# PEER expert loop: the diagonal weight tile made on VectorE, two rows behind the dot, in place of ScalarE

## The chip, the cores and the metric

One core of one Trainium2 chip runs the whole program. The metric is the device time of one execution in microseconds, smaller being better. Times in this text are microseconds unless marked ns. TensorE (PE) multiplies matrices, with its weight load shown apart as PEld; VectorE is DVE, ScalarE is ACT, GpSimd is POOL, SyncE is SP.

## The reference, cut to what matters

The program is a two-layer decoder trunk (256 tokens, width 1024). Each layer has a token mixer and then a retrieval step over 16384 single-neuron experts. Only the latter is touched by the change:

```python
# per token: 8 heads, 16 experts each, indices idx and softmax weights wts already chosen
def block(args):                      # 128 tokens at a time
    xb, ib, wb = args
    u_sel = u_tab[ib]
    act = gelu(einsum('thkd,td->thk', u_sel, xb), approximate=False)
    return einsum('thk,thkd->td', act * wb, v_tab[ib])
```

For each token, 8 x 16 = 128 rows of two tables are fetched. The dot product of the token with the u row goes through gelu, is multiplied with the softmax weight, and scales the v row, which is summed over the 128 rows.

## The kernel before, in words

The tokens are two blocks of 128, one token on each partition. The u and v tables stand side by side in memory, so that one gather fetches 2048 floats for each of 128 tokens, 1 MB in all. In this text that is a "row": one of 16 ranks (TOPK) of one of 8 heads (EH). A block has 128 rows, a layer has two blocks, and the program has two layers: 512 rows.

Every engine has its own instruction stream, and semaphores are all that orders them. In the step `("experts", b)` each engine runs a loop over the heads (`Fori`), with 16 rows written out in its body:

- GpSimd (line 487) gathers row i into slot i % 8 of a ring of 8 slots (RING), as soon as `row_used` says that the row eight before it is done with. Every eight rows it copies eight indices to `stage` (line 484). In block 0 the slots 6 and 7 are held back until the last projection step before the experts is done.
- VectorE (line 1212) waits for the gather, and takes the product with `h` and its sum over 1024 elements into `dots[:, i]`. The operation is recorded as CUSTOM_DVE_ANT_0 and is followed by a short DVE_READ_ACCUMULATOR2_ANT. After each row it does one piece of the top-16 selection for the head that comes two heads later (`select_head`, lines 1039 to 1098). Many of its operations are linked: each waits for the one before. In block 1, head 6 carries the layer norm of block 0 in place of a selection, and head 7 carries nothing. So 14 heads of each layer carry a selection. Near the end of a selection VectorE waits for an exp that ScalarE makes (line 904, read at line 1096).
- ScalarE copies 16 softmax weights of the head to `wst` (line 888), and for each row computes gelu (line 894), multiplies it with the weight into `gw` (line 897), and multiplies the 128x128 identity with `gw` into `diag[:, i % 4]` (line 900).
- TensorE (line 569) multiplies `diag` with the two halves of the v row and adds into the PSUM tile `acc`. Each f32 matmul is recorded as two, so a row shows as four. Its end raises `row_used`, for which GpSimd and the maker of `diag` wait (`row_used` starts at 8).

After block b's rows VectorE reads `acc` in the step `("ln2", b)` (line 1179), before it starts block b + 1. After block 1 it goes on to a layer norm, on which the next layer, or the output, depends. At the end of layer 0's experts GpSimd also makes four pieces of split weights for the next layer (line 446).

## Time and profile before

| | us |
|---|---|
| median of 3 executions (2198.63 to 2202.82) | 2198.73 |
| the profiled execution's own time | 2198.63 |
| its span in the profile | 2196.8 |
| TensorE busy | 1835.7 |
| VectorE busy | 1296.4 |
| GpSimd busy | 1228.2 |
| ScalarE busy | 1026.3 |
| gathers of expert rows: 512, moving 542 MB | |
| bytes read from memory over the span | 654 MB |

"Busy" is the sum of an engine's own instructions. It is an average over stages with different limits, and has to be read by stage. The span begins and ends with the profiled work, and the device time lies 1.8 us around it. In the timeline each row has the start, the duration, engine, line, operation, the tiles written and read, and in square brackets how long the engine was idle before and what it waited for ("issue": nothing that the profile shows). Runs of like instructions are merged into one row with their count, and the duration is then that of the whole run.

### The profile page before, as it was taken

How to read it: one execution, taken by the hardware profiler on the slowest of the kernel's cores; microseconds unless marked ns; L12 is line 12 of the kernel's file. 1: busy time of each engine (PE TensorE's matmuls, PEld its weight loads, DVE VectorE, ACT ScalarE, POOL GpSimd, SP SyncE). 2: the span in 40 equal slices, each digit the busy share in tenths (PEclk: the TensorE clock that was granted, in tenths of full speed). 3: DMA queues.
4: the chain of work that ended last, by engine and by line, in shares of the span. 5: the costliest groups of instructions: out<-in, count | busy, mean ns of one | idle time of the engine just before them, and what ended most of it. 6: DMA issues, size and time to landing. Idle time of an engine off the chain costs nothing. (4 is left out here: it accounts for less than half of the span.)

```text
span 2196.8 us, 29162 instructions
## 1 busy us (share of the span) xinstructions
PE 1835.7 (84%) x7040; PEld 1082.0 (49%) x7040; DVE 1296.4 (59%) x3194; ACT 1026.3 (47%) x2321; POOL 1228.2 (56%) x796
## 2 busy tenths in 40 slices
PE   8899998977877777788788999989888777788776
PEld 7787776942222222223287877768422322222222
DVE  3663034567777777776545621335777777777764
ACT  4553454445454454444346434444444545444443
POOL 5552665735555556565655536656366565565663
PEclk9999999989999999999999999999899999999999
DMA  7320443689999999999743214436699999999996
GB/s 261 111 85 31 152 143 125 216 339 427 428 428 427 427 426 428 428 427 427 333 135 116 77 48 152 146 125 244 270 427 428 427 428 428 426 427 427 428 427 294
DMA packets 105488, 656.29 MB, mean 299 GB/s; under 512 B 11712, under 2 KB 11840, under 8 KB 39232
## 3 DMA queue, kind: packets, MB, share of 16 engines
q0 software_dynamic: 74592, 542.36, 58.8%
q1 hardware_dynamic: 30816, 112.91, 15.3%
q8 instruction: 45, 0.74, 0.1%
q14 instruction: 35, 0.29, 0.0%
HBM read 654.17 MB, written 1.05 MB: 298 GB/s over the span
## 5 line engine op out<-in xcount | busy, mean ns | idle before, releaser
L569 PE MATMUL acc<-arena 128*128 128x512 f32 x1536 | 760.4, 625 | 231.0 <-ACT arena L900 228.5
L487 POOL DMA_INDIRECT arena<-experts_dram,stage x384 | 535.7, 1395 | 338.0 <-PE acc L569 235.1
L446 POOL TENSOR_TENSOR raw_r<-raw,w_hi 128x1024 fp32r<-128x1024 f32 x192 | 472.2, 2488 | 286.9 <-ACT w_hi L836 286.7
L1212 DVE CUSTOM_DVE_ANT_0 arena<-arena,h 128x1024 f32<-128x1024 f32 x384 | 477.5, 1244 | 252.2 <-DMA arena<-experts_dram,stage 169.1
L569 PEld LDWEIGHTS acc<-arena 128*128 128x128 f32 x1536 | 272.5, 193 | 709.2 <-issue 709.0
L894 ACT ACTIVATE gel<-dots 128x1 f32<-128x1 f32 x512 | 103.1, 201 | 521.2 <-DVE dots L1212 520.5
L569 PE MATMUL acc<-hidden,arena 128*128 128x512 f32 x512 | 246.1, 614 | 26.2 <-ACT arena L900 24.4
L836 ACT ACTIVATE w_hi<-raw 128x1024 fp32r<-128x1024 f32 x200 | 203.2, 1053 | 132.0 <-DMA raw<-weights_dram 104.9
L487 POOL DMA_INDIRECT hidden<-experts_dram,stage x128 | 163.6, 1279 | 152.2 <-PE acc L569 97.9
L900 ACT ACTIVATE arena<-cst,gw 128x128 f32<-128x128 f32 x512 | 205.6, 402 | 88.2 <-ACT gw L897 39.2
L1212 DVE CUSTOM_DVE_ANT_0 hidden<-hidden,h 128x1024 f32<-128x1024 f32 x128 | 156.8, 1227 | 64.7 <-issue 37.5
L524 PE MATMUL psum<-w_hi,hidden_r 128*128 128x512 f32 x416 | 167.4, 402 | 24.4 <-DVE raw_r L1123 12.1
L569 PEld LDWEIGHTS acc<-hidden,arena 128*128 128x128 f32 x512 | 96.2, 197 | 178.1 <-issue 178.1
L897 ACT ACTIVATE gw<-gel,wst 128x1 f32<-128x1 f32 x512 | 150.7, 294 | 47.5 <-ACT gel L894 0.4
L524 PE MATMUL psum<-hidden_r,w_hi 128*128 128x256 f32 x576 | 165.7, 288 | 2.1 <-POOL raw_r L446 2.1
L526 PE MATMUL psum<-w_hi,hidden_r 128*128 128x512 f32 x416 | 164.9, 396 | 0.0
L525 PE MATMUL psum<-raw_r,hidden_r 128*128 128x512 f32 x416 | 164.6, 396 | 0.0
L526 PE MATMUL psum<-hidden_r,raw_r 128*128 128x256 f32 x576 | 163.6, 284 | 0.0
L525 PE MATMUL psum<-hidden_r,w_hi 128*128 128x256 f32 x576 | 163.6, 284 | 0.0
L524 PEld LDWEIGHTS psum<-hidden_r,w_hi 128*128 128x128 f32 x576 | 111.4, 193 | 3.7 <-issue 3.3
L525 PEld LDWEIGHTS psum<-hidden_r,w_hi 128*128 128x128 f32 x576 | 111.2, 193 | 0.5 <-issue 0.5
L526 PEld LDWEIGHTS psum<-hidden_r,raw_r 128*128 128x128 f32 x576 | 111.2, 193 | 0.0
(249 smaller groups left out, 2139.9 us busy)
## 6 DMA issues: line engine op xcount, KB each, us to landing
raw<-weights_dram SPq DMA_DIRECT2D x208, 512.0 KB, 3.5
arena<-experts_dram,stage POOLq DMA_INDIRECT x384, 13.8
lnr<-lnrows_dram POOLq DMA_DIRECT2D x4, 1024.0 KB, 6.1
hidden<-experts_dram,stage POOLq DMA_INDIRECT x128, 13.7
cst<-consts_dram SPq DMA_DIRECT2D x1, 1640.0 KB, 15.1
par<-params_dram POOLq DMA_DIRECT2D x2, 616.0 KB, 10.4
h<-x_dram SPq DMA_DIRECT2D x2, 512.0 KB, 5.4
out_dram<-h SPq DMA_DIRECT2D x2, 512.0 KB, 5.3
```

The costliest lines, as they stand in the source:

```text
L446: nc.gpsimd.tensor_tensor(w_lo[:, s, :], raw[:, s, :], w_hi[:, n % HIS, :].bitcast(F32), ALU.subtract).then_inc(w_lo_ready, 1)
L487: nc.gpsimd.indirect_dma_start(slots[i % RING][:, :], None, experts[:, :], bass.IndirectOffsetOnAxis(stage[:, i:i + 1], 0)).then_inc(slot_ ...
L524: mm(dst, left[0], right[0], start=start, stop=False)
L525: mm(dst, left[0], right[1], start=False, stop=False)
L526: return mm(dst, left[1], right[0], start=False, stop=stop)
L569: last = mm(acc[:, c * 512:(c + 1) * 512], diag[:, i % 4, :], slots[i % RING][:, D + c * 512:D + (c + 1) * 512], start=False, stop=ends)
L836: AC(w_hi[:, n % HIS, :], raw[:, raw_slot(L, piece), :], ACT.Copy).then_inc(w_hi_ready, 1)
L894: AC(gel[:, i:i + 1], dots[:, i:i + 1], ACT.Gelu).then_inc(dot_used, 1)
L897: link(AC(gw[:, i:i + 1], gel[:, i:i + 1], ACT.Copy, scale=wst[:, i:i + 1]), r if looped else None)
L900: AC(diag[:, i % 4, :], ident, ACT.Copy, scale=gw[:, i:i + 1]).then_inc(diag_ready, 1)
L1212: nc.vector.tensor_tensor_reduce(slots[s][:, 0:D], slots[s][:, 0:D], h[:, b, :], 1.0, 0.0, ALU.mult, ALU.add, dots[:, i:i + 1]).then_inc(d ...
```

## The change

ScalarE keeps the gelu and the exp. The staging copy of the 16 weights, and the making of `diag`, move to VectorE. There one operation takes the identity times `gel` times `wst`, so the tile `gw` is gone. In VectorE's order the diag of row j stands behind the dot of row j + 2 and the selection piece after that; at a head's end the diags of rows 14 and 15 follow without a dot between, ahead of the rest of the selection. The semaphore `dot_used` is gone, and `gelu_ready` counts gelus.

```diff
--- before.py
+++ after.py
@@ -74,7 +74,6 @@
 RANKS = EH * TOPK
 AHEAD = 2
 SELECT_LINKS = 20
-ROW_LINKS = TOPK
 
 
 def steps():
@@ -270,7 +269,7 @@
         idxu = sb("idxu", NB * RANKS, U32)
         stage = sb("stage", 16, U32)
         wts = sb("wts", NB * RANKS)
-        wst, dots, gel, gw = sb("wst", 16), sb("dots", 16), sb("gel", 16), sb("gw", 16)
+        wst, dots, gel = sb("wst", 16), sb("dots", 16), sb("gel", 16)
         tsum, trec = sb("tsum", 1), sb("trec", 1)
 
         smallT = at(6656, T)
@@ -340,7 +339,7 @@
         top_ready, texp_ready, idx_ready = (sem(n) for n in ("top_ready", "texp_ready", "idx_ready"))
         slot_in = [sem(f"slot_in{i}") for i in range(RING)]
         idx_staged, wts_staged = sem("idx_staged"), sem("wts_staged")
-        dot_ready, dot_used, diag_ready, row_used = (sem(n) for n in ("dot_ready", "dot_used", "diag_ready", "row_used"))
+        dot_ready, gelu_ready, diag_ready, row_used = (sem(n) for n in ("dot_ready", "gelu_ready", "diag_ready", "row_used"))
         acc_filled, acc_drained, base_ready = sem("acc_filled"), sem("acc_drained"), sem("base_ready")
 
         def place(L, step):
@@ -815,13 +814,11 @@
             AC = nc.scalar.activation
             links = [0]
 
-            def link(ins, r=None):
+            def link(ins):
 
                 links[0] += 1
                 ins.then_inc(act_step, 1)
-                act.wait_ge(act_step, links[0] if r is None else r * ROW_LINKS + links[0])
-                if r is not None:
-                    act.nop(nofuse=True)
+                act.wait_ge(act_step, links[0])
 
             def inv_sqrt(dst, src, tmp, ready):
                 link(AC(tmp, src, ACT.Ln))
@@ -835,7 +832,6 @@
                     act.wait_ge(*used(m // len(SPLIT_PIECES), SPLIT_PIECES[m % len(SPLIT_PIECES)]))
                 AC(w_hi[:, n % HIS, :], raw[:, raw_slot(L, piece), :], ACT.Copy).then_inc(w_hi_ready, 1)
 
-            act.sem_inc(dot_used, TOPK)
             for L in range(DEPTH):
                 for step in STEPS:
                     kind = step[0]
@@ -880,24 +876,11 @@
                         n0 = (L * NB + step[1]) * RANKS
                         g0 = (L * NB + step[1]) * EH
 
-                        b = step[1]
-
-                        def head(r, beside, looped=True):
-                            act.wait_ge(idx_ready, r + (g0 + 1))
-                            act.nop(nofuse=True)
-                            AC(wst[:, :], wts[:, bass.ds(r * TOPK + b * RANKS, TOPK)], ACT.Copy).then_inc(wts_staged, 1)
-                            act.wait_ge(wts_staged, r + (g0 + 1))
-                            act.nop(nofuse=True)
+                        def head(r, beside):
                             for i in range(TOPK):
                                 act.wait_ge(dot_ready, r * TOPK + (n0 + i + 1))
                                 act.nop(nofuse=True)
-                                AC(gel[:, i:i + 1], dots[:, i:i + 1], ACT.Gelu).then_inc(dot_used, 1)
-                                act.wait_ge(dot_used, r * TOPK + (n0 + i + 1 + TOPK))
-                                act.nop(nofuse=True)
-                                link(AC(gw[:, i:i + 1], gel[:, i:i + 1], ACT.Copy, scale=wst[:, i:i + 1]), r if looped else None)
-                                act.wait_ge(row_used, r * TOPK + (n0 + i + RING - 3))
-                                act.nop(nofuse=True)
-                                AC(diag[:, i % 4, :], ident, ACT.Copy, scale=gw[:, i:i + 1]).then_inc(diag_ready, 1)
+                                AC(gel[:, i:i + 1], dots[:, i:i + 1], ACT.Gelu).then_inc(gelu_ready, 1)
                                 if i == 12 and beside == "select":
                                     act.wait_ge(top_ready, r + (g0 + AHEAD + 1))
                                     act.nop(nofuse=True)
@@ -909,10 +892,9 @@
                         turns = EH - AHEAD if step[1] else EH
                         with act.Fori(0, turns) as r:
                             head(r, "select")
-                        links[0] += ROW_LINKS * (turns - 1)
-                        if b:
-                            head(EH - 2, "norm", False)
-                            head(EH - 1, None, False)
+                        if step[1]:
+                            head(EH - 2, "norm")
+                            head(EH - 1, None)
                         continue
                     ps = bank(L, step)
                     bk, use = place(L, step)
@@ -1199,18 +1181,30 @@
 
                         def head(r, beside, looped):
 
+                            dve.wait_ge(diag_ready, r * TOPK + (n0 + 1))
+                            dve.wait_ge(idx_ready, r + (g0 + 1))
+                            dve.nop(nofuse=True)
+                            CP(wst[:, :], wts[:, bass.ds(r * TOPK + b * RANKS, TOPK)]).then_inc(wts_staged, 1)
                             choose = iter(())
                             if beside == "select":
                                 choose = select_head(L, r + (b * EH + AHEAD), r if looped else None)
                             elif beside == "norm":
                                 choose = norm(base[:, 0, :], 0, L * 4 + 3, h2_ready)
-                            for i in range(TOPK):
-                                s = i % RING
-                                dve.wait_ge(dot_used, r * TOPK + (n0 + i + 1))
-                                dve.wait_ge(slot_in[s], r * 32 + (n0 // RING + i // RING + 1) * 16)
-                                dve.nop(nofuse=True)
-                                nc.vector.tensor_tensor_reduce(slots[s][:, 0:D], slots[s][:, 0:D], h[:, b, :], 1.0, 0.0, ALU.mult, ALU.add, dots[:, i:i + 1]).then_inc(dot_ready, 1)
-                                next(choose, None)
+                            for i in range(TOPK + 2):
+                                if i < TOPK:
+                                    s = i % RING
+                                    dve.wait_ge(slot_in[s], r * 32 + (n0 // RING + i // RING + 1) * 16)
+                                    dve.nop(nofuse=True)
+                                    nc.vector.tensor_tensor_reduce(slots[s][:, 0:D], slots[s][:, 0:D], h[:, b, :], 1.0, 0.0, ALU.mult, ALU.add, dots[:, i:i + 1]).then_inc(dot_ready, 1)
+                                    next(choose, None)
+                                if i >= 2:
+                                    j = i - 2
+                                    if j == 0:
+                                        dve.wait_ge(wts_staged, r + (g0 + 1))
+                                    dve.wait_ge(gelu_ready, r * TOPK + (n0 + j + 1))
+                                    dve.wait_ge(row_used, r * TOPK + (n0 + j + RING - 3))
+                                    dve.nop(nofuse=True)
+                                    TS(diag[:, j % 4, :], ident, gel[:, j:j + 1], wst[:, j:j + 1], ALU.mult, ALU.mult).then_inc(diag_ready, 1)
                             for _ in choose:
                                 pass
```

## Rows read from the trace of the kernel before

**Rows 1.** The page: span, busy time, DMA share in 40 slices, two costly groups.

```profile
span 2196.8 us, 29162 instructions
...
PE 1835.7 (84%) x7040; PEld 1082.0 (49%) x7040; DVE 1296.4 (59%) x3194; ACT 1026.3 (47%) x2321; POOL 1228.2 (56%) x796
...
DMA  7320443689999999999743214436699999999996
...
L900 ACT ACTIVATE arena<-cst,gw 128x128 f32<-128x128 f32 x512 | 205.6, 402 | 88.2 <-ACT gw L897 39.2
...
L897 ACT ACTIVATE gw<-gel,wst 128x1 f32<-128x1 f32 x512 | 150.7, 294 | 47.5 <-ACT gel L894 0.4
```

**Rows 2.** Busy time by stretch in layer 0's expert steps (clock, DMA share, GB/s last).

```profile
520.00:770.00 250.00, 197.00 (x408) 73.02 (x406) 182.32 (x518) 125.26 (x342) 142.67 (x116) 0.98 1.01 427
770.00:800.00 30.00, 23.84 (x51) 9.01 (x52) 21.25 (x69) 15.47 (x44) 13.73 (x13) 1.00 1.01 427
```

**Rows 3.** Gathers of line 487, window 840 to 1000: issue to landing.

```profile
DMA to landing us min/median/max: 11.3/13.8/14.2
```

**Rows 4.** The same line, window 430 to 520: issue to landing.

```profile
DMA to landing us min/median/max: 5.6/11.9/17.7
```

**Rows 5.** VectorE's timeline in the first head of layer 0's experts.

```profile
463.28 1.23 DVE L1212 CUSTOM_DVE_ANT_0 arena<-arena,h 128x1024 f32<-128x1024 f32 x1
...
469.78 1.23 DVE L1212 CUSTOM_DVE_ANT_0 arena<-arena,h 128x1024 f32<-128x1024 f32 x1 [0.31 <-ACT gel L894]
...
482.21 1.23 DVE L1212 CUSTOM_DVE_ANT_0 arena<-arena,h 128x1024 f32<-128x1024 f32 x1 [0.31 <-ACT gel L894]
...
484.74 1.23 DVE L1212 CUSTOM_DVE_ANT_0 arena<-arena,h 128x1024 f32<-128x1024 f32 x1 [0.65 <-DMA arena<-experts_dram,stage]
...
494.07 0.17 DVE L1096 TENSOR_REDUCE tsum<-arena 128x1 f32<-128x16 f32 x1 [0.33 <-ACT arena L904]
...
494.93 1.23 DVE L1212 CUSTOM_DVE_ANT_0 hidden<-hidden,h 128x1024 f32<-128x1024 f32 x1
```

**Rows 6.** VectorE groups by shape, window 470 to 1080.

```profile
L1098 DVE TENSOR_SCALAR wts<-arena,trec 128x16 f32 x14 | 3.3, 234 | 2.5 <-DVE trec L1097 2.5
...
L1110 DVE TENSOR_SCALAR arena<-arena,mv,rstd 128x1024 f32<-128x1024 f32 x1 | 0.8, 812 | 1.8 <-ACT rstd L828 1.8
```

**Rows 7.** The copy of line 1041, window 440 to 1074 (ns min/median/max).

```profile
L1041 DVE COPY arena<-arena x14: 287/289/292, 464.4 to 974.0; 128x256 f32 x14
```

**Rows 8.** All engines' timeline at the same start: TensorE and GpSimd.

```profile
467.23 13.35 PE L569 MATMUL acc<-arena 128*128 128x512 f32 x24 [4.34 <-ACT arena L900]
...
471.19 0.19 POOL L484 COPY stage<-idxu 128x8 uint32 x1 [7.12 <-PE acc L569]
...
472.15 1.64 POOL L487 DMA_INDIRECT arena<-experts_dram,stage  x1 [0.77 <-POOL stage L484]
```

**Rows 9.** Timeline where layer 0 goes from block 0 to block 1.

```profile
772.14 1.23 DVE L1212 CUSTOM_DVE_ANT_0 hidden<-hidden,h 128x1024 f32<-128x1024 f32 x1 [0.88 <-issue]
...
777.14 1.28 DVE L1179 TENSOR_TENSOR arena<-arena,acc 128x512 f32<-128x512 f32 x2 [3.77 <-issue]
...
778.86 1.23 DVE L1212 CUSTOM_DVE_ANT_0 arena<-arena,h 128x1024 f32<-128x1024 f32 x1 [0.43 <-DVE arena L1179]
...
781.53 1.96 PE L569 MATMUL acc<-arena 128*128 128x512 f32 x4 [1.06 <-ACT arena L900]
...
785.33 0.97 POOL L487 DMA_INDIRECT arena<-experts_dram,stage  x1 [0.77 <-POOL stage L484]
```

**Rows 10.** Timeline at the end of layer 0's experts.

```profile
1075.21 12.47 POOL L446 TENSOR_TENSOR raw_r<-raw,w_hi 128x1024 fp32r<-128x1024 f32 x4
...
1082.13 3.35 DVE L1212 CUSTOM_DVE_ANT_0 arena<-arena,h 128x1024 f32<-128x1024 f32 x1
...
1095.60 1.29 DVE L1179 TENSOR_TENSOR arena<-arena,acc 128x512 f32<-128x512 f32 x2 [4.53 <-issue]
```

**Rows 11.** Timeline at the end of layer 1's experts.

```profile
2180.99 1.23 DVE L1212 CUSTOM_DVE_ANT_0 hidden<-hidden,h 128x1024 f32<-128x1024 f32 x1 [1.19 <-issue]
...
2183.57 1.95 PE L569 MATMUL acc<-hidden,arena 128*128 128x512 f32 x4 [0.47 <-ACT arena L900]
...
2185.62 1.28 DVE L1179 TENSOR_TENSOR arena<-arena,acc 128x512 f32<-128x512 f32 x2 [3.39 <-issue]
```

## The prediction

> **What bounds the kernel now.** I read the page first, for where the time lies; then busy time by stretch, for the two long expert steps; then the landing times of the gathers; then the timeline at the places where an expert step starts, changes block and ends. The reader should see this. Two plateaus of DMA at nine tenths or more fill about 30 of 40 slices [rows 1]. Inside them the transfer engines are full (share 1.01, 427 GB/s), and they stay full where block 0 gives way to block 1, while VectorE has 182 of 250 us and TensorE 197 of 250 [rows 2]. One gather brings 128 x 2048 f32 = 1.049 MB, so a row takes 1.049/427 = 2.456 us and a head of 16 rows 39.3 us. 256 rows a layer make 629 us, 1257 us of the span. In the steady state a gather lands 13.8 us after its issue [rows 3], because it queues behind others; with the queue nearly empty it took 5.6 us [rows 4]. The ring has 8 slots, 19.6 us: 13.8 in flight and 5.8 from landing to the next issue. This is the spare time on which the change draws. ScalarE's chain gelu, scale, diag is not a bound.
>
> **The change, part by part.** *Taken from ScalarE*: 512 scalings (151 us) and 512 diag products (206 us) [rows 1], and the staging copy. All of it lay beside transfers, so it is worth nothing by itself.
>
> *Added to VectorE's time.* What VectorE needs for one head when it never waits can be read at the start of the step, where eight rows have already landed. Dots of rows 0 to 8 start at 463.28 and 482.21, 18.93 us; rows 8 to 14 take 494.93 - 482.21 = 12.72, of which 0.34 is wait for a gather (0.65 less the usual 0.31) and 0.33 the wait for ScalarE's exp [rows 5]; rows 14 and 15 are 1.23 each. That is 33.8 us, or 33.4 without the exp wait, which I expect to vanish as ScalarE reaches that exp without the scaling and the product ahead of it, 0.29 + 0.40 us earlier [rows 1]. Now the diag product, one source 128x128, two scalars: a 128x16 of that kind takes 234 ns and a 128x1024 takes 812 ns [rows 6], 0.573 ns an element, so 234 + 112 x 0.573 = 298 ns. Its waits should be met before it is reached; the 0.31 us gap that follows a linked operation then stands before the diag and not before the dot, and the dot at 494.93, with two waits of its own, followed a 0.23 us operation with no idle time [rows 5]. So I take 0.30 us a row, 4.8 a head, plus 0.5 for the new staging copy with its wait and 0.2 for more register work: 38.9 us a head against 39.3. Lower bound 0.21 a row (the result overlaps the next operation by the 0.08 of the reads), 37.5 us; upper bound 0.61 (the gap of 0.31 paid a second time), 43.9 us, which is over the transfers' 39.3. I take the low side because the dot at 494.93 is the nearest case of an operation behind waits already met. The cover is thin: 0.4 us in 39.3.
>
> A page of the Trainium skill speaks against this change. First the row: in the same loop the copy of line 1041, one source in SBUF, took 287 to 292 ns in all 14 cases [rows 7], though GpSimd was issuing gathers beside it. The skill (SBUF — State Buffer, section SBUF: two separate sides) says that such a two-port operation and GpSimd's writing of descriptors shut each other out for a whole instruction. By the row the sum needs no term; by the rule it is the lock rival below.
>
> *The lag of two rows.* diag(i) now stands behind dot(i+2) and a piece of the selection. In the steady state this lengthens landing-to-issue by 2 x 2.456 us plus a dot, less ScalarE's scaling and product: about 5.8 + 4.5 = 10 us, leaving 9 in flight, more than 5.6. So the plateaus stay full. The lag is paid where the transfers are empty or TensorE is waited for:
>
> - Start of each layer's experts. Dot 0 started at 463.28 and dot 3 at 469.78 [rows 5]; TensorE began row 0 at 467.23 and the ninth gather was issued at 472.15 [rows 8]. Now diag 0 stands where dot 3 stood, plus 0.4 for the staging copy, 0.3 for itself and 0.1 to TensorE: 470.6, 3.4 us later. Transfers had run dry there, so 3.4 us is lost; twice, 6.8.
> - Block 0 to block 1. The last dot started at 772.14, VectorE could read the sum at 777.14, dot 0 followed at 778.86, TensorE's row 0 at 781.53, the ninth gather at 785.33 [rows 9]. After the last dot (1.23) come two diags that are ready, the third 0.3 later, and TensorE still has rows 13, 14, 15 to do at 1.95 us, instead of one: 1.23 + 0.4 + 5.85 = 7.5 us in place of 5.0, so VectorE's wait ends 2.5 us later. Then row 0's diag comes 0.5 + 6.5 + 0.3 + 0.1 = 7.4 us after dot 0 instead of 2.7: 4.7 later. The ninth gather is issued at 785.33 + 7.2 = 792.5 and lands at 798.1 with the 5.6 of [rows 4]; a full queue would have landed it at 772.14 + 9 x 2.456 = 794.2. Loss 3.9 us, twice, 7.8. The skill (DMA: Bandwidth & Descriptors, Anatomy of one DMA) fits a gather at 2.0 us plus size over 436 GB/s, an estimate of 4.4 us here, by which this loss would be 2.7.
> - End of layer 0's experts. GpSimd's four splits (12.47 us from 1075.21) slow the dots to 3.35 us, and the sum is read at 1095.60 [rows 10]. The last gather is issued some 4 us later, so the splits start 4 us later and meet more of the last rows, and three rows are left for TensorE: 3 to 6.3 us, I take 5.
> - End of layer 1's experts. Last dot 2180.99, one row of TensorE from 2183.57, sum read at 2185.62 [rows 11]. Now 1.23 + 0.4 + 3 x 1.95 = 7.5 us after the dot starts instead of 4.6: 2.8. Both ends are on the path, as layer norm follows.
>
> Sum: 6.8 + 7.8 + 5 + 2.8 = 22.4 us. The profiled execution took 2198.63 us (span 2196.8), 0.1 under the median 2198.73, so 2198.6 + 22.4 = 2221.0.
>
> **The rivals.** *VectorE becomes the bound.* If a diag costs 0.45 us (gap partly paid), a head takes 33.4 + 7.2 + 0.7 = 41.3, 2.0 over the transfers, in 28 heads with a selection: 56 us, of which little adds to the 22, about 2270; at 0.61 it is 4.6 x 28 = 129, 2350. It decides from 0.33 us a row. For it: VectorE has only 5.5 us a head to spare. Against it: the dot without a gap.
> *The lock.* Each diag waits for a gather being issued, or holds one up: GpSimd is busy 0.57 of the time [rows 2] and an issue takes 0.97 to 1.64 us [rows 8, 9], so at most 0.55 to 0.93 us a row, of which I take 0.5: 8 a head, 7.6 over, 28 heads, 213 us, 2430. Against it: the copy that never stretched.
> *No change.* The transfers lose nothing, the landing times stretch no further than the ring allows, and the ends cost their 5 us less what ScalarE's shorter queue gives: 2199 to 2203. For it: three fifths of a gather's 13.8 us is queueing. Against: row 8 is issued late where nothing is queued.
> *Faster.* With fewer gathers in flight each is served faster: if the period fell from 2.456 to 2.40 us (437 GB/s) over some 480 rows, 27 us would come back and the result be 2194. It decides from 1.9% of rate. For it: nothing but that the queue would be shorter; against: rate 427 in both stretches, with different queues.
> *Less than I sum.* The block change is absorbed and layer 0's end costs the low 3: about 13 us, 2211. I count this into the forecast's own case.
>
> **How the numbers follow.** Forecast's case (2206 to 2245) 0.66, VectorE the bound 0.20, lock 0.04, no change 0.06, faster 0.04. A measurement here tells 0.2%, 4.4 us, from no change. Faster 0.05, same 0.07, slower 0.88 (a little moved to the small sides, as the ends could hide). Range: low 2206; high to 2275, the middle price of the VectorE case. Outside lie no change, faster, the lock and the dearest fifth of the VectorE case, 0.18. The likeliest case alone would be 2206 to 2245.
>
> **What the changed profile would show.** Diags on VectorE near 0.30 us, 512 of them; the exp wait gone; landing median near 9 us instead of 13.8; DMA share still 1.0 inside the plateaus but a hole of about 4 us after each block change, and the ninth gather 3.4 us later at each start; after each last dot three rows on TensorE. If VectorE is idle for less than 0.3 us a head while DMA falls under 0.98 throughout, it is the bound and I am wrong by the price of a diag. If diags show 0.5 us or more, or stretched copies, it is the lock. If the holes are absent, the lag was covered.

## The result and the profile after

The changed kernel took 2239.11 us (median of 4, 2237.63 to 2242.73), the kernel before 2200.34 on the same chip (median of 4, 2198.63 to 2202.82): ratio 1.0178, 95% interval 1.0160 to 1.0196, slower by 38.8 us. On another chip it took 2239.18 (5 runs) beside 2203.98 (23 runs): 1.0165 [1.0150, 1.0179]. I forecast 2221 in a range of 2206 to 2275. The direction was right, the loss lies where I looked for it, and the time is in the range; but the loss is 1.6 to 1.7 times what I summed, as two terms of the sum were too small and a third loss was not in it.

The page after, with the rows that answer to [rows 1]; the diag product is now a group of VectorE:

```profile
span 2237.3 us, 27307 instructions
...
PE 1852.7 (83%) x7040; PEld 1095.2 (49%) x7040; DVE 1455.1 (65%) x3738; ACT 647.9 (29%) x1249; POOL 1168.8 (52%) x796
...
DMA  7321443689999999999633214447699999999996
...
L1207 DVE TENSOR_SCALAR arena<-cst,gel,wst 128x128 f32<-128x128 f32 x512 | 184.7, 368 | 91.9 <-ACT gel L883 22.6
```

ScalarE fell by 378 us of busy time and VectorE rose by 159. Neither says anything of the end. Busy time by stretch in layer 0's experts (us, then busy time of PE, PEld, DVE, ACT, POOL, granted clock, DMA share, GB/s), against [rows 2]:

```profile
520.00:770.00 250.00, 197.57 (x407) 73.35 (x405) 210.61 (x634) 45.07 (x126) 139.33 (x114) 0.97 1.01 426
770.00:800.00 30.00, 20.38 (x41) 8.08 (x42) 21.77 (x57) 8.71 (x17) 10.81 (x11) 0.91 0.98 415
```

The plateau of block 0 is as full as before (426 against 427 GB/s), with VectorE at 211 of 250 us. The gathers of line 486 from issue to landing, first in the window 840 to 1000 [rows 3], then in 430 to 520 [rows 4]:

```profile
DMA to landing us min/median/max: 7.1/8.9/10.3
```

```profile
DMA to landing us min/median/max: 5.4/8.6/17.2
```

The median fell from 13.8 to 8.9 us in the first of them: the lag takes 4.9 us from the time that a gather may queue. The price of a diag, from its own rows and from the first head's timeline, and the copy that answers to [rows 7] (ns min/median/max, first and last start):

```profile
L1207 DVE TENSOR_SCALAR arena<-cst,gel,wst x512: 333/346/589, 474.6 to 2220.7; 128x128 f32<-128x128 f32 x171
```

```profile
468.29 1.23 DVE L1198 CUSTOM_DVE_ANT_0 arena<-arena,h 128x1024 f32<-128x1024 f32 x1
...
474.61 0.35 DVE L1207 TENSOR_SCALAR arena<-cst,gel,wst 128x128 f32<-128x128 f32 x1 [0.33 <-DVE arena L1034]
474.88 1.22 DVE L1198 CUSTOM_DVE_ANT_0 arena<-arena,h 128x1024 f32<-128x1024 f32 x1
```

```profile
L1023 DVE COPY arena<-arena x14: 288/290/293, 469.4 to 988.0; 128x256 f32 x14
```

A diag is recorded at 0.35 us, but the next dot starts 0.27 us after it, with no idle time (474.88 - 474.61): a row costs VectorE 0.27, a little under my 0.30. The dot-to-dot time of the first head, eight of whose rows had landed, is 38.0 us (468.29 to 506.32).

The change of block in layer 0, all engines, against [rows 9]:

```profile
780.04 1.23 DVE L1198 CUSTOM_DVE_ANT_0 hidden<-hidden,h 128x1024 f32<-128x1024 f32 x1 [0.22 <-DMA hidden<-experts_dram,stage]
...
787.48 1.29 DVE L1161 TENSOR_TENSOR arena<-arena,acc 128x512 f32<-128x512 f32 x2 [5.19 <-PE acc L568]
...
789.48 1.23 DVE L1198 CUSTOM_DVE_ANT_0 arena<-arena,h 128x1024 f32<-128x1024 f32 x1
...
795.80 0.35 DVE L1207 TENSOR_SCALAR arena<-cst,gel,wst 128x128 f32<-128x128 f32 x1 [0.33 <-DVE arena L1034]
...
796.29 8.02 PE L568 MATMUL acc<-arena 128*128 128x512 f32 x12 [5.49 <-DVE arena L1207]
...
797.28 0.33 PEld L568 LDWEIGHTS acc<-arena 128*128 128x128 f32 x1 [0.52 <-issue]
...
798.13 0.33 PEld L568 LDWEIGHTS acc<-arena 128*128 128x128 f32 x1 [0.52 <-issue]
...
800.25 0.19 POOL L483 COPY stage<-idxu 128x8 uint32 x1 [11.05 <-PE acc L568]
...
801.21 0.96 POOL L486 DMA_INDIRECT arena<-experts_dram,stage  x1 [0.77 <-POOL stage L483]
```

The sum is read 7.4 us after the last dot, the first diag comes 6.3 us after dot 0, and the ninth gather is issued 21.2 us after the last dot (13.2 before). TensorE had been idle 5.5 us. Its row 0 starts at 796.29, but GpSimd may stage only at 800.25. The row's four matmuls end at 800.04 in the trace, so it took 3.75 us instead of the 1.95 of [rows 9]. Its matmuls start 0.85 us apart, as the weight loads do here (797.28, 798.13), where at the full clock it is 0.43. The hole in the transfers that follows shows by stretch:

```profile
780.00:800.00 20.00, 13.07 (x27) 5.30 (x26) 13.03 (x37) 5.11 (x10) 5.09 (x6) 0.87 0.97 410
800.00:820.00 20.00, 16.74 (x35) 6.03 (x34) 16.59 (x52) 1.42 (x7) 8.89 (x11) 0.96 0.85 329
```

Against 427 GB/s that is (17 + 98)/427 x 20 = 5.4 us without transfer; in layer 1 the like window, 1910 to 1930, has 297 GB/s, 6.1 us. The granted clock of 0.87 is a mean over 20 us; for 790 to 800 it is 0.74. With starts twice as far apart, row 0 ran at the lower level, 1.2 GHz.

The end of layer 0's experts, against [rows 10]:

```profile
1093.48 10.78 DVE L1198 CUSTOM_DVE_ANT_0 arena<-arena,h 128x1024 f32<-128x1024 f32 x1 [0.93 <-DMA arena<-experts_dram,stage]
...
1093.94 9.22 POOL L445 TENSOR_TENSOR raw_r<-raw,w_hi 128x1024 fp32r<-128x1024 f32 x4
...
1104.67 10.86 PE L568 MATMUL acc<-arena 128*128 128x512 f32 x20 [10.02 <-DVE arena L1207]
...
1119.06 1.29 DVE L1161 TENSOR_TENSOR arena<-arena,acc 128x512 f32<-128x512 f32 x2 [6.52 <-PE acc L568]
```

One dot took 10.78 us and lay over all four splits of GpSimd (9.22 us). TensorE waited 10.0 us and then worked off five rows in one run (20 matmuls). The end of layer 1's experts, against [rows 11], is as forecast, 7.1 us from the last dot to the sum:

```profile
2219.05 1.23 DVE L1198 CUSTOM_DVE_ANT_0 hidden<-hidden,h 128x1024 f32<-128x1024 f32 x1 [0.93 <-DMA hidden<-experts_dram,stage]
...
2226.18 1.28 DVE L1161 TENSOR_TENSOR arena<-arena,acc 128x512 f32<-128x512 f32 x2 [5.11 <-PE acc L568]
```

**Where the time went.** I cut each expert step by its first dots, last dots and reads of the sum, all from VectorE's timeline. A stretch is given as before's time, then what is added. The last column, "outside", is the rest of the span: all stages that the change does not touch.

| us | block 0 first to last dot | to block 1's first dot | block 1 first to last dot | to the sum | experts in all | outside |
|---|---|---|---|---|---|---|
| before, layer 0 / 1 | 308.9 / 308.3 | 6.7 / 6.7 | 311.0 / 310.4 | 5.8 / 4.6 | 1262.3 | 934.5 |
| after | +2.9 / +4.3 | +2.7 / +2.8 | +8.2 / +5.7 | +4.7 / +2.5 | +33.8 | +6.7 |
| after, second profile | +2.8 / +4.3 | +2.7 / +2.8 | +5.7 / +6.2 | +4.3 / +2.5 | +31.4 | +11.3 |
| before, second profile | +0.3 / -0.1 | +1.7 / 0 | -2.2 / 0 | 0 / 0 | -0.3 | +9.1 |

The kernel before shows a surplus outside too when profiled again, so it belongs to the execution and not to the change. The first profile of before is simply a short one: each of the 13 profiles taken after it, of whatever kernel, has 4 to 14 us more outside. Against the median of before on the other chip, 2203.98, the change loses 35.2 us, close to the 31 to 34 of its expert steps.

### The profile page after: what moved, and what is told of

Read it like the earlier page. It is cut to its first block, busy times and chain, and to the rows that moved or that the text cites. A ratio compares the mean times of both kernels' runs of the same rounds, so it can differ in the third digit from the quotient of the medians.

```text
span 2237.3 us, 27307 instructions
## 1 busy us (share of the span) xinstructions
PE 1852.7 (83%) x7040; PEld 1095.2 (49%) x7040; DVE 1455.1 (65%) x3738; ACT 647.9 (29%) x1249; POOL 1168.8 (52%) x796
## 4 chain that ended last, share of the span: by engine, by line
PE 38%; DMA 25%; DVE 18%; issue 13%; ACT 4%; POOL 1%; DVEq 1%; POOLq 0%; ACTq 0%; SPq 0%
DMA arena<-experts_dram,stage 22%; PE acc L568 10%; PE psum L523 6%; PE psum L525 6%; PE psum L524 6%; DVE arena L1198 4%; DVE arena L1233 3%; DMA hidden<-experts_dram,stage 1%; DVE arena L1207 1%; ACT w_hi L833 1%; DVE arena L1068 1%; DVE arena L1070 1%; DMA raw<-weights_dram 1%; DVE arena L1072 1%; PE psum L684 1%
## 5 line engine op out<-in xcount | busy, mean ns | idle before, releaser
L568 PE MATMUL acc<-arena 128*128 128x512 f32 x1536 | 774.2, 640 | 246.7 <-DVE arena L1207 245.1
L486 POOL DMA_INDIRECT arena<-experts_dram,stage x384 | 498.9, 1299 | 337.6 <-PE acc L568 256.8
L568 PEld LDWEIGHTS acc<-arena 128*128 128x128 f32 x1536 | 284.4, 201 | 737.0 <-issue 737.0
L568 PE MATMUL acc<-hidden,arena 128*128 128x512 f32 x512 | 240.7, 603 | 34.7 <-DVE arena L1207 32.8
L1207 DVE TENSOR_SCALAR arena<-cst,gel,wst 128x128 f32<-128x128 f32 x512 | 184.7, 368 | 91.9 <-ACT gel L883 22.6
L486 POOL DMA_INDIRECT hidden<-experts_dram,stage x128 | 158.9, 1242 | 127.2 <-PE acc L568 59.8
L1198 DVE CUSTOM_DVE_ANT_0 hidden<-hidden,h 128x1024 f32<-128x1024 f32 x128 | 156.2, 1221 | 16.9 <-DMA hidden<-experts_dram,stage 16.8
L483 POOL COPY stage<-idxu 128x8 uint32 x64 | 17.9, 279 | 180.6 <-PE acc L568 176.3
## 6 DMA issues: line engine op xcount, KB each, us to landing
cst<-consts_dram SPq DMA_DIRECT2D x1, 1640.0 KB, 15.6
```

The source lines that it names most:

```text
L486: nc.gpsimd.indirect_dma_start(slots[i % RING][:, :], None, experts[:, :], bass.IndirectOffsetOnAxis(stage[:, i:i + 1], 0)).then_inc(slot_ ...
L568: last = mm(acc[:, c * 512:(c + 1) * 512], diag[:, i % 4, :], slots[i % RING][:, D + c * 512:D + (c + 1) * 512], start=False, stop=ends)
L1198: nc.vector.tensor_tensor_reduce(slots[s][:, 0:D], slots[s][:, 0:D], h[:, b, :], 1.0, 0.0, ALU.mult, ALU.add, dots[:, i:i + 1]).then_inc(d ...
L1207: TS(diag[:, j % 4, :], ident, gel[:, j:j + 1], wst[:, j:j + 1], ALU.mult, ALU.mult).then_inc(diag_ready, 1)
```

## The experiments

A ratio is to the kernel before on the same chip, with its 95% interval. "Experts" is the change of both expert steps against the first profile of before, as in the table. The first three move the lag.

**Experiment 1: the product on VectorE, right behind its own dot.**

```diff
-                            for i in range(TOPK + 2):
+                            for i in range(TOPK + 0):
...
-                                if i >= 2:
-                                    j = i - 2
+                                if i >= 0:
+                                    j = i - 0
```

> The changed kernel with the diag of row i straight behind row i's own selection piece, no lag. If the lag of two rows is the cost, this gives back nearly all of the 39 us: 2196 to 2206 us, with block-change waits of VectorE near 5.0 us again (7.4 in the changed kernel). If the work moved to VectorE is the cost (0.26 us a row measured, less the exp wait), it stays at 2230 to 2240 us, and more where VectorE waits for the gelu.

Measured: 2241.21 us, 1.0156 [1.0119, 1.0193]; experts +35.0. The stretch 520 to 770, and VectorE's first wait in it (us in total, times, longest):

```profile
520.00:770.00 250.00, 197.54 (x395) 69.21 (x393) 201.95 (x624) 44.46 (x123) 137.24 (x111) 0.97 1.00 415
```

```profile
DVE arena L1207 <- ACT gel L883: 23.5, 42, 1.0
```

No wait for a gather is left in this window: VectorE, held up by the gelu, is the bound, and a head takes 40.6 us. The ends are cheap, with 4.3 us from block 0's last dot to its sum. So the lag buys full plateaus and costs the ends, and both prices are about the same.

**Experiment 2: the product one row behind.**

```diff
-                            for i in range(TOPK + 2):
+                            for i in range(TOPK + 1):
...
-                                if i >= 2:
-                                    j = i - 2
+                                if i >= 1:
+                                    j = i - 1
```

> The changed kernel with a lag of one row. Lag theory: about half of the 39 us, 2212 to 2225 us; the wait after a block's last dot about 6 us. Load theory: as the changed kernel, 2235 to 2242 us. If the loss is a threshold (the ring's spare time used up only by the second row) it lies near 2205 us.

Measured: 2221.6 us, 1.0062 [1.0035, 1.0089]; experts +13.1: +1.9/+1.0, +1.2/+1.1, +3.7/+0.8, +2.7/+0.8 in the table's columns. The same two views:

```profile
520.00:770.00 250.00, 194.47 (x408) 70.57 (x408) 212.19 (x637) 45.07 (x126) 146.74 (x115) 1.00 1.01 427
```

```profile
DVE arena L1207 <- ACT gel L883: 6.9, 27, 0.3
```

One row is enough to fill the plateau. What the second row of lag adds is paid at every start, block change and end; it is most of the change's loss.

**Experiment 3: the kernel before, with ScalarE's product two rows behind.** The work stays where it was; only the lag is added.

```diff
-                            for i in range(TOPK):
+                            for i in range(TOPK + 2):
+                                if i < TOPK:
...
-                                act.wait_ge(row_used, r * TOPK + (n0 + i + RING - 3))
-                                AC(diag[:, i % 4, :], ident, ACT.Copy, scale=gw[:, i:i + 1]).then_inc(diag_ready, 1)
+                                if i >= 2:
+                                    j = i - 2
+                                    act.wait_ge(row_used, r * TOPK + (n0 + j + RING - 3))
+                                    AC(diag[:, j % 4, :], ident, ACT.Copy, scale=gw[:, j:j + 1]).then_inc(diag_ready, 1)
```

> The kernel before, ScalarE keeping all its work, only its diag made two rows behind. Lag theory: slower by 25 to 40 us (a little less than the changed kernel, since no selection piece stands between), 2225 to 2240. Load theory: within 5 us of before, 2195 to 2205.

Measured: 2259.72 us, 1.0242 [1.0201, 1.0283]; experts +57.8. The lag alone, with VectorE's load unchanged, loses more than the whole change. It loses in the plateaus too, where ScalarE's exp and its two table loads stand ahead of diags that are already late:

```profile
861.92 1.28 ACT L907 ACT_TABLE_LOAD   x1
...
863.45 1.28 ACT L895 ACT_TABLE_LOAD   x1
```

```profile
880.00:920.00 40.00, 32.54 (x63) 11.75 (x61) 27.31 (x79) 16.26 (x49) 20.67 (x18) 0.91 1.00 404
```

On VectorE the diags do not queue behind these loads, which is how I read the 24 us between the two kernels' expert steps; I did not test it by itself.

**Experiment 4: the kernel before, with a spare product on VectorE after each row.** Nobody reads it. It measures VectorE's load by itself.

```diff
+                                dve.wait_ge(spare_done, r * TOPK + (n0 + i + 1))
+                                dve.nop(nofuse=True)
+                                TS(spare, ident, cst[:, C_ONES:C_ONES + 1], cst[:, C_ONES + 1:C_ONES + 2], ALU.mult, ALU.mult).then_inc(spare_done, 1)
```

> The kernel before, with 512 extra 128x128 products of identity and two scalars on VectorE, one after each row's selection piece, into a tile that nobody reads. Lag theory: VectorE has room, 0 to 5 us slower, 2199 to 2206. Load theory: 30 us or more slower, 2230 up.

Measured: 2208.19 us, 1.0013 [0.9995, 1.0030], which is what the kernel before shows beside itself (experiment 8). First the stretch, then the last rows of layer 0:

```profile
520.00:770.00 250.00, 197.66 (x410) 72.72 (x409) 212.70 (x616) 124.91 (x343) 137.00 (x117) 0.98 1.01 427
```

```profile
1077.83 9.22 POOL L448 TENSOR_TENSOR raw_r<-raw,w_hi 128x1024 fp32r<-128x1024 f32 x4
1078.22 9.92 DVE L1215 CUSTOM_DVE_ANT_0 arena<-arena,h 128x1024 f32<-128x1024 f32 x1 [0.97 <-issue]
```

VectorE is at 213 of 250 us and the transfers stay full. In its one profile the experts are +6.4: +2.0 behind block 0's last dot in layer 0, where the second profile of before has +1.7, and +3.2 behind block 1's. There one dot of 9.92 us lies over all four of GpSimd's splits, much as in the changed kernel, though here no product lags. So the lag is not what makes the long dot. The times of 10 runs show no loss: the load of the moved work costs at most 0.3%, the upper end of the interval, and nothing that can be told from noise. The rival in which VectorE becomes the bound falls for the change as it stands; experiment 1 shows that it holds without the lag.

**Experiment 5: each product placed by hand.** The lag is one or two rows only where the selection piece or a table load delays the gelu.

```diff
-                            for i in range(TOPK + 2):
+                            for i in range(TOPK):
...
-                                if i >= 2:
-                                    j = i - 2
+                                for j in {6: (), 7: (6,), 8: (7,), 9: (8, 9), 14: (), 15: (14, 15)}.get(i, (i,)):
```

> The changed kernel, each diag placed after its own selection piece where that piece is long enough to cover the gelu (rows 0 to 5 and 8 to 13) and one row later where it is short (rows 6, 7, 14). If lag and waiting for the gelu are the two costs and the moved work itself costs the 3 us of the load run, this is 2200 to 2212 us on the chip of the last call (before 2205). If one more cost of moving the diag to VectorE exists, it stays near the lag-one kernel, 2218 to 2225.

Measured: 2219.73 us, 1.0078 [1.0060, 1.0096]; experts +14.1. It is no better than a lag of one (the intervals overlap) and misses the gain that I expected.

```profile
DVE arena L1206 <- ACT gel L883: 16.9, 32, 1.0
```

VectorE still waits 16.9 us in the 250 for gelus: up to 0.93 us (at 579.37 in the timeline) and 1.04 (at 586.52), each behind a table load of 1.28 us, and about 0.27 us elsewhere. The spare time of a head is too small for them.

**Experiment 6: the changed kernel, TensorE kept busy.** Six additions of zero stand ahead of a block's first row, to undo the slow first row at the block change.

```diff
+                        for c in range(6):
+                            mm(acc[:, c % 2 * 512:(c % 2 + 1) * 512], zero, cst[:, 0:512], start=False, stop=False)
```

> The changed kernel with six more additions of zero on TensorE ahead of each block's first row, filling the 5.5 us idle time after the block change. If the lower granted clock behind that idle time is what the forecast missed, the first rows take 1.95 us again instead of about 3.9 and the time falls by 4 to 8 us against the changed kernel (2239 to 2244 on such chips). If the clock is no cost, it is unchanged within 2 us, or a little slower where the additions run into the first row.

Measured: 2234.89 us, 1.0142 [1.0123, 1.0161]. TensorE's timeline at the block change, and the stretch of the hole:

```profile
791.89 5.31 PE L563 MATMUL acc<-cst 128*128 128x512 f32 x12
797.54 1.95 PE L570 MATMUL acc<-arena 128*128 128x512 f32 x4 [0.34 <-DVE arena L1209]
```

```profile
800.00:820.00 20.00, 15.47 (x33) 5.33 (x33) 16.90 (x57) 1.62 (x8) 11.30 (x10) 1.00 0.91 349
```

Row 0 takes 1.95 us again at full clock, and the ninth gather is issued 20.2 us after the last dot instead of 21.2. Layer 0's hole is 3.7 us, (427 - 349)/427 x 20, instead of 5.4 (5.1 in the changed kernel's second profile). In layer 1 the ninth gather also comes a microsecond earlier, but the window 1910 to 1930 still has only 309 GB/s, 5.5 us against 6.1. So TensorE's clock was 1.4 to 1.7 us of the one hole and about half a microsecond of the other. But experts stayed at +33.2 against +33.8, because block 0, with the starts, cost +3.6/+5.5 instead of +2.9/+4.3. The ninth gather came earlier there too (10.9 and 10.0 us after dot 0 instead of 11.7), so why the stretch grew is open. The 4 us by which this run is shorter lie outside the expert steps, where executions vary; I do not credit them to the edit.

**Experiment 7: the changed kernel, GpSimd's splits held back until the layer's experts are summed.**

```diff
                     if kind == "ln2" and step[1] == 1 and L + 1 < DEPTH:
+                        pool.wait_ge(acc_filled, NB * (L + 1))
                         for piece in first_group(L + 1):
```

> The changed kernel with GpSimd's four splits at the end of layer 0's experts started only when the last row is summed. If their meeting with the last dots and diags is the 4.7 us between the growth of that wait (10.4 us) and layer 1's (7.1), the time falls by 3 to 6 us against the changed kernel. If the splits are needed early by the next layer, it is unchanged or slower.

Measured: 2233.11 us, 1.0130 [1.0112, 1.0148]. In layer 0, block 1 with its end goes from +12.9 (+10.0 in the second profile) to +2.0: the splits beside the last dots cost 8 to 11 us. Part of it comes back. The layer norm behind the sum now runs beside the splits, here against the same two operations of the changed kernel:

```profile
1115.19 2.68 DVE L1093 TENSOR_SCALAR arena<-arena,mv,rstd 128x1024 f32<-128x1024 f32 x1 [1.79 <-ACT rstd L826]
1117.90 3.24 DVE L1095 TENSOR_TENSOR arena<-arena,lnr 128x1024 f32<-128x1024 f32 x1
```

```profile
1123.89 0.81 DVE L1092 TENSOR_SCALAR arena<-arena,mv,rstd 128x1024 f32<-128x1024 f32 x1 [1.79 <-ACT rstd L825]
1124.73 1.23 DVE L1094 TENSOR_TENSOR arena<-arena,lnr 128x1024 f32<-128x1024 f32 x1
```

That is 3.9 us longer, on the path. From the sum to layer 1's first dot it is 468.5 us, against 461.7 and 464.8 in the two profiles of the changed kernel. How much of the total comes back is less sure than that: this stretch varies by itself, with 460.0 and 463.7 us in the two profiles of the kernel before.

**Experiment 8: the kernel before once more**, unchanged.

> The kernel before itself, for a second profile and for the spread. Theory that 5 to 7 us of the difference between the two first profiles lie outside the expert steps and are the run's own: its first dot starts later than 463.3, by 1 to 6 us, and the ratio is 1.000 within 0.002. Theory that they belong to the change: the first dot is at 463.3 again.

Measured: 2207.77 us (2199.61 to 2215.35, 12 runs), 1.0015 [0.9999, 1.0030]. The first dot of its profile, which answers to the 463.28 of [rows 5]:

```profile
468.65 1.23 DVE L1212 CUSTOM_DVE_ANT_0 arena<-arena,h 128x1024 f32<-128x1024 f32 x1
```

It starts 5.4 us later than in the first profile, as late as in the changed kernel, while the expert steps agree within 0.3 us. So half a dozen microseconds between two spans say nothing here; the two expert steps do.

**Experiment 9: the changed kernel once more**, unchanged, on one chip with the next three.

> The changed kernel once more, beside the next three on one chip. If the loss of the change is its own and not the chip's, 1.015 to 1.020 of before, 2236 to 2243 us, first dot to sum read of the two expert steps some 320 us each as in its first profile (318.9 and 329.6 in layer 0, 320.1 and 323.3 in layer 1). If the 6.7 us by which the stretches outside the experts were longer in the first profile belong to that execution, the milestones outside the experts move by several us here while those inside stay within 2.

Measured: 2239.18 us, 1.0165 [1.0150, 1.0179]; experts +31.4, outside +11.3. The loss is the change's own. The long dot is there again (1092.38, 10.79 us), so it was no accident of one execution.

**Experiment 10: the changed kernel with both repairs**, those of experiments 6 and 7.

```diff
+                        for c in range(6):
+                            mm(acc[:, c % 2 * 512:(c % 2 + 1) * 512], zero, cst[:, 0:512], start=False, stop=False)
...
+                        pool.wait_ge(acc_filled, NB * (L + 1))
```

> The changed kernel with both repairs: six zero additions on TensorE ahead of a block's first row, and GpSimd's splits held back until layer 0's experts are summed. If the two costs lie at different places (TensorE's low clock after its idle time at a block's start; the splits beside the last dots of layer 0), the gains add: 4 + 6 = 10 us less than the changed kernel on the same chip, about 2229. If the splits only move their cost behind the sum and the zero additions gain nothing that a fuller queue would not give, 0 to 3 us less.

Measured: 2234.16 us, 1.0141 [1.0124, 1.0158], 5.0 us less than experiment 9, not the 10 of the sum of gains; the intervals overlap. Experts are +24.2 against +31.4, but 3.7 us come back between the layers (468.5 against 464.8). Even with both, the lag's +24 stays.

**Experiment 11: the kernel before, only the splits held back**, by the line of experiment 7.

> The kernel before with nothing but GpSimd's splits held back until layer 0's experts are summed. If the gain seen with the change comes from its lag (three rows stand open beside the splits), before gains little: its last dots wait less, 0 to 4 us less, 2195 to 2199 at before's usual 2199, ratio 0.998 to 1.0. If the splits cost the same with either placement of the product, it gains the 6 us that the changed kernel gained, ratio 0.997. If the work moved behind the sum is then waited for at the next layer's start, it is up to 10 us slower, 1.004.

Measured: 2207.55 us, 1.0016 [1.0003, 1.0029]. Experts -1.3, with 4.6 us from the last dot to the sum instead of 5.8. Between the layers it is 468.3 us against 463.7 in before's second profile. In the kernel before there was little to win: the splits overlapped four dots at 2.1 to 3.4 us each [rows 10], with one row open behind them.

**Experiment 12: the kernel before, splits held back and TensorE kept busy**, four zero additions at each layer's start.

```diff
+                        for c in range(0 if b else 4):
+                            mm(acc[:, c % 2 * 512:(c % 2 + 1) * 512], zero, cst[:, 0:512], start=False, stop=False)
```

> The kernel before with the splits held back and four zero additions on TensorE ahead of each layer's first row: a try to beat both kernels. Before's first row at 467.23 came after a wait of 4.3 us and its clock was not lowered at the block change, so the additions should give at most 2 us a layer; with the late splits 2192 to 2199, ratio 0.996 to 1.0. If the first dots set the start in any case, it is the same as the run with late splits alone.

Measured: 2200.99 us, 0.9992 [0.9980, 1.0004]. Experts -6.8 in its profile, of it -2.1/-1.2 in block 0 of the two layers. Its median is the lowest of the experiments, and its ratio 0.0024 under experiment 11 on the same chip, but against the kernel before the interval includes 1: no version was shown to beat it. The gain in block 0 has a visible cause. In the kernel before, row 0 of each layer's experts took 3.75 us in the trace, after 4.3 us of idle time [rows 8]; here it takes 1.95, and the ninth gather is issued 7.1 us after dot 0 instead of 8.9. Two more readings: between the layers it is 463.8 us here, although the same two operations of the layer norm take 2.68 and 3.24 us, so the longer 468.3 of experiment 11 is not all due to the splits. And experiment 10 is 33.2 us slower than this one on the same chip. With both repairs in both kernels (here the additions stand at the layers' starts alone), the change costs as much as without.

## Why the prediction was right in its kind and too small in its size

**Right.** The plateau of block 0 stays full, and what ScalarE was relieved of is worth nothing by itself. A diag costs VectorE 0.27 us (0.30 forecast), the first head takes 38.0 us where I had VectorE's work at 38.9, and the wait for the exp is gone. Landing fell to 8.9 us (9 forecast); some of that agreement is luck, as the terms that I named, 2 x 2.456 + 1.23 - 0.29 - 0.40, give 5.5 us for the lag and not the 4.5 that I wrote, and so 8 in flight. The rate inside the plateaus stayed at 426 to 427 GB/s with 8.9 us in flight as with 13.8, so the rival "faster" fell. The ordering of the rivals held: the load alone costs nothing that can be measured (experiment 4), and the lag alone costs at least as much as the change (experiment 3).

**The starts**, 3.4 us each: the stretch to block 0's last dot grew by 2.9 and 4.3, and the ninth gather is issued 11.7 us after dot 0 instead of 8.9. Right.

**The end of layer 1**, 2.8 us: measured +2.5. Right.

**The block changes**, "Loss 3.9 us, twice, 7.8": this term was too small; the holes are 5.4 and 6.1 us. Up to dot 0 the steps held (the sum is read 2.4 and 2.5 us later; 2.5 forecast). Two things failed behind it.

- I priced TensorE's row 0 at its usual 1.95 us, though my own step left TensorE idle for 5.5 us before it. It took 3.75, at the lower level of 1.2 GHz, and the ninth gather was issued 21.2 us after the last dot instead of 20.4. The start of the experts in the kernel before already showed this price: 3.75 us for row 0 after 4.3 us of idle time. With a full clock (experiment 6) the holes are 3.7 and 5.5 us, so in layer 1 the clock is the smaller part.
- I priced the lateness of the ninth gather alone. By the trace's landing times it comes 3.5 us (layer 0) and 4.1 us (layer 1) later than one row behind the gather before it, which is near my 3.9. But the queue is still thin then: the next one lands 3.5 us behind it and the one after that 2.8 (3.6 and 2.7 in layer 1), instead of 2.45. These add 1.4 us to each hole.

**"So the plateaus stay full"** holds for block 0 but not for all of block 1. With 8.9 us in flight instead of 13.8, a late issue shows. In layer 1 two issues lie 5.5 us apart (2114.11 and 2119.59 in GpSimd's timeline), and behind them the rate falls for a while:

```profile
2115.00:2125.00 10.00, 8.86 (x19) 2.90 (x17) 8.25 (x25) 1.01 (x5) 5.57 (x5) 1.00 1.01 393
```

In the kernel before the same gather is issued 5.0 us behind the one before it (2079.57), and its transfers stay full. The heads concerned take 40.5 and 42.2 us, against 39.2 and 40.5 before: +3.0, in no term of my sum. Block 1 of layer 1 is +5.7 and +6.2 in the two profiles; what lies in it beside the block change's hole are these heads. What makes those two issues late I did not test.

**The end of layer 0**, "3 to 6.3 us, I take 5": this term failed most. The kind was right (the splits meet more of the last rows), but I spread their cost at 3.35 us a dot, as in [rows 10]. The trace shows one dot of 10.78 us over all four splits, and TensorE idle for 10.0 us with a backlog of rows behind it. The price can be read from the runs with the splits held back. From block 0's last dot to the sum of block 1, layer 0 takes 328.2 us in experiment 7 and 321.9 in experiment 11, which is the change without the splits: +6.3, beside the 3.9 + 2.8 that I had for a block change and a plain end. With the splits in their place it is +15.6 and +12.7 over the kernel before. So the splits add 6 to 9 us to the loss, where I had 5 - 2.8 = 2.2. In experiment 7 itself they are worth 8 to 11 us within the step, and some of that comes back in the layer norm.

What decides between one long dot and four short waits stays open. It is not the lag, as experiment 4 has the long dot too.

A page of the Trainium skill bears on this (SBUF — State Buffer, section SBUF: two separate sides): VectorE and GpSimd share a pair of ports, which an operation of VectorE with two SBUF sources and one of GpSimd that reads SBUF can only hold in turn, each for its whole instruction. Beside the splits the trace agrees that one side waits: the dot went from 1.23 to 10.78 us, and in the layer norm the two-source operation from 1.23 to 3.24. The page also has the side that starts first hold the ports. That the traces do not bear out: the dot began 0.46 us ahead of the splits and waited for all four. In experiments 3 and 4 the splits began 0.4 us ahead of the dot, and it also waited for all four (9.91 and 9.92 us). In the kernel before they began 1.6 us ahead, and there splits and dots went in turn. Beside the gathers no such wait shows: all 14 copies of line 1023 took 288 to 293 ns. So the prediction's lock rival, aimed at gathers, fell.

**The sum.** Of the +33.8 and +31.4 us in the expert steps I forecast 22.4. The missing 9 to 11 are, from the table: starts -0.5 and +0.9; from block 0's last dot to the sum, layer 0 15.6 and 12.7 against 3.9 + 5 (above all the splits), layer 1 11.0 and 11.5 against 3.9 + 2.8 (the larger hole and the two late heads). What the profiles show beyond that, 7 and 11 us, lies outside the experts, where two profiles of the kernel before differ by 9.1 as well; the kernel before, from which I started, was at the short end of its own times (2198.63, where its medians on the other chips are 2204 to 2205). The changed kernel was never seen under 2237 while the kernel before ranges from 2198 to 2215; why its executions lie so close together stays open.

## What to carry to other kernels

A lag that fills a pipeline is paid once at every start, change and end of it, by its whole length and by what the idle engine loses besides. A lag of two rows gave +34 us here and one row +13; with none it was +35, as VectorE then waits for the gelu in every head. So try the shortest lag that lets the work be ready. When a change shortens the queue of a full resource, its plateaus may look the same and still have lost their cover against the next late issue. And when an edit leaves TensorE idle for several microseconds, its next operations may run at the lower clock; look in the trace of the kernel before for what such a wait did there.

## What the runs showed that I had not expected

- One VectorE dot of 1.23 us lasted 10.78 and 10.79 us beside four GpSimd products of 9.22 us in all, and 9.9 us in experiments 3 and 4, whether it began half a microsecond ahead of them or behind. In the kernel before, where the first product began 1.6 us ahead, the four took 12.47 us and each dot 2.1 to 3.4.
- TensorE's row of four matmuls, 1.95 us, took 3.75 after 5.5 us of idle time, with starts 0.85 instead of 0.43 us apart. The kernel before has the same at each layer's start, after 4.3 us. With zero additions in the idle time it took 1.95.
- A 128x128 product with two scalars on VectorE is recorded at 346 ns, but the next operation starts 0.27 us after it.
- The expert steps of one kernel agree within 0.3 us between two profiles (before) or 3 us (after), while the rest of the span moves by up to 9 us.
